# Eight rows of a first head from 8 by 8 sums, and the second head's choice among the first dots

## The chip, the core and the metric

The kernel runs on one core of a Trainium2 chip. TensorE (PE) multiplies matrices, VectorE (DVE) and ScalarE (ACT) compute on rows of 128 partitions, GpSimd (POOL) here asks for gathers by a list of row numbers, and SyncE (SP) asks for all other transfers. Sixteen DMA engines carry both. Each engine works through its own list of instructions in order and waits on semaphores where another's result is needed. The metric is the time of one execution on the device in microseconds, the median of the runs.

## What is computed

Two blocks follow each other on 256 tokens of width 1024 (and 256 context tokens in the first). The first has two layers. Each layer has a mixer (a gated MLP in chunks in layer 0, gated linear attention in layer 1), a layer norm, and then a mixture of experts, `peer_ffn`. The second block is dense. The change touches the mixture alone:

```python
q = (xb @ w_q).reshape(PEER_BLOCK, PEER_HEADS, 2, PEER_HALF)          # 8 heads
s = jnp.einsum('thpd,pkd->thpk', q, sub_keys)                         # two lists of 128 scores for a token and head
s1, i1 = lax.top_k(s[:, :, 0], PEER_TOPK)                             # the 16 best of each
s2, i2 = lax.top_k(s[:, :, 1], PEER_TOPK)
cand_s = s1[..., :, None] + s2[..., None, :]                          # 16 x 16 sums
top_s, pos = lax.top_k(cand_s, PEER_TOPK)                             # the 16 best sums
idx = i1 * PEER_NKEYS + i2  (at pos)
act = jax.nn.gelu(einsum('thkd,td->thk', u_tab[idx], xb)) * softmax(top_s)
out = einsum('thk,thkd->td', act, v_tab[idx])
```

The lists come out sorted. A sum of place i of one list and place j of the other has at least (i+1)(j+1) sums that are no smaller, itself among them; so the eight best sums lie among the first eight of either list.

## The kernel before

Tokens are handled in tiles of 128, one token a partition. `experts` is made twice. *Stage 1* is layer 0, four tiles (256 tokens, 256 context tokens), 8 heads each: 32 choices of 16, 512 rows. *Stage 2* is layer 1, two tiles, 256 rows. A "row" is one gather for all 128 tokens of a tile: 2048 floats from a table that holds u and v of an expert side by side.

For each row n, POOL asks for the gather (line 2027). DVE multiplies the u half with the token and sums it, a *dot* (line 2131). ACT applies Gelu (2162), multiplies by the softmax share (2168) and spreads the weight on a diagonal (2175). PE multiplies the diagonal with the v half and adds it to the tile's sum (line 86), and then counts `rows_used`. Eight rows are held (`ROW_RING = 8`): the request for row n waits until PE has used row n-8, and for a head's first row also until the head's row numbers are out (`places_set`). In stage 2 rows 4 to 7 lie where weights of the mixer before landed, so each also waits until PE has used those weights (`chunk_used`).

The row numbers of a head come from `pick`, some two dozen DVE instructions that depend on each other: maxima of either list, their indices, the 256 sums, their best sixteen, and then the decoding (shift, mask, compare with 0 to 15, multiply, reduce) to `place`. `pick` is a generator with 22 stops. The choices of heads 0 and 1 are made whole ahead of the first dot (`first_pick`); that of head g+2 is made in pieces among the dots of head g, two stops after each dot. After a choice ACT takes the Exp of its sums (`asked`), and DVE scales them to shares (`shares`); heads 0 and 1 share one load of ACT's Exp table, and each later head's Exp stands behind the last row of the head two before it.

In stage 1 the first half of the tokens has been through the mixer when the rows begin, and the second half goes through it *beside* the rows: after certain rows each engine does a piece of it. The first piece on DVE, right after dot 0, is the conditioned input (lines 620 and 622), which reads two rows of the modulation that SP loads into `u` (line 329) once PE has made all scores of the first half. In stage 2 the mixer's last products come ahead: DVE makes low halves of weights (line 1773, or 592 in stage 1) that PE needs for the split product, PE makes the queries and the scores, and ACT copies the scores out (line 1248, or 578 in stage 1) before it takes the first Exp.

Of the kernel before, what the change touches and what calls it, by code (L numbers as in the profile page):

```python
# [21 lines left out]
ALU = mybir.AluOpType  # L22
ACT = mybir.ActivationFunctionType
AX_X = mybir.AxisListType.X

P = 128
# [14 lines left out]
PEER_EXPERTS = PEER_KEYS * PEER_KEYS  # L41
# [213 lines left out]
def first_mix(k, sem, x, h, buf, given_landed, conditioned):  # L255
# [7 lines left out]
    H, K = PEER_HEADS, PEER_KEYS  # L263
    nc, given = k.nc, k.given
    V, S = nc.vector, nc.scalar
# [460 lines left out]
    def dve_first_picks(dve, first_pick):  # L726

        yield 143.5

        dve.wait_ge(copied[0], 1)  # L730
        first_pick(0)
        yield 164

        dve.wait_ge(copied[1], 4)
        first_pick(1)

    def vector(dve, step, s, first_pick):
        works = [dve_h1(dve, step, s), dve_v_norm(dve, step, s), dve_gates(dve, s), dve_rows(dve, step, s), dve_turns(dve, s),
# [26 lines left out]
def second_mix(k, sem, x, h, buf, before, chosen):  # L765
# [1027 lines left out]
    def vector(dve, step, first_pick):  # L1793
# [130 lines left out]
        first_pick(0)  # L1924
        low_part(dve, 26)
        low_part(dve, 27)
        first_pick(1)

        dve.wait_ge(copied, 2)

# [40 lines left out]
def chosen_sems(k, sem):  # L1971

    if not k.chosen:
        k.chosen.update({n: sem(n) for n in ("iota_set", "places_set", "rows_used", "dots_done", "exp_asked", "exp_done",
                                             "shares_set", "gelu_done", "weighed", "diag_set", "summed")})
    return k.chosen


def experts(k, sem, layer, tiles, h, scores, m):
# [9 lines left out]
    G = len(tiles) * H  # L1989
    V, S = k.nc.vector, k.nc.scalar  # L1990
    e = Kit()
    iota_set, places_set, rows_used, dots_done, exp_asked, exp_done, shares_set, gelu_done, weighed, diag_set, summed = [
        chosen_sems(k, sem)[n] for n in ("iota_set", "places_set", "rows_used", "dots_done", "exp_asked", "exp_done",
                                         "shares_set", "gelu_done", "weighed", "diag_set", "summed")]
    rows, diag = m.rows, m.diag
    (spare, s16, i16, i16f, cand, spare2, top, pos, part, partf, hot, found, row, iota, iotaf, place, less, share, total,
# [17 lines left out]
    def pool(pool, wait_picks_free, wait_row_free):  # L2014
        wait_picks_free(pool)
        k.nc.gpsimd.iota(iota[:, :], [[1, TK]], base=0, channel_multiplier=0).then_inc(iota_set, 1)
        for g in range(G):

            pool.wait_ge(places_set, first_head + g + 1)
            for c in range(TK):  # L2020
                n = g * TK + c
                if n < ROW_RING:
                    wait_row_free(pool, n)
                else:

                    pool.wait_ge(rows_used, first_row + n + 1 - ROW_RING)
                k.nc.gpsimd.indirect_dma_start(rows[:, n % ROW_RING, :], None, k.given["p_uv"],  # L2027
                                               bass.IndirectOffsetOnAxis(place[:, g % 4, c:c + 1], 0))\
                    .then_inc(landed(n), 16)

    def pick(dve, step, g):

        slot = g % 4
        half = [scores[:, (2 * g + p) * K:(2 * g + p + 1) * K] for p in range(2)]
        for p in range(2):
            step.mark(V.max(s16[:, p, 0:8], half[p]))
            yield
        for p in range(2):
            step.settle()
            step.mark(V.max_index(i16[:, p, 0:8], s16[:, p, 0:8], half[p]))  # L2040
            yield
            step.mark(V.match_replace(spare[:, p, :], s16[:, p, 0:8], half[p], LOWEST))
            yield
        for p in range(2):
            step.settle()
            step.mark(V.max(s16[:, p, 8:16], spare[:, p, :]))
            yield
        for p in range(2):
            step.settle()
            step.mark(V.max_index(i16[:, p, 8:16], s16[:, p, 8:16], spare[:, p, :]))  # L2050
            yield
        step.settle()
        step.mark(V.tensor_tensor(cand[:, :].rearrange("p (i j) -> p i j", i=TK),
                                  s16[:, 0, :].unsqueeze(2).to_broadcast([P, TK, TK]),
                                  s16[:, 1, :].unsqueeze(1).to_broadcast([P, TK, TK]), ALU.add))
        step.mark(V.tensor_copy(i16f[:, :, :], i16[:, :, :]))
        yield
        step.settle()
        step.mark(V.max(top[:, slot, 0:8], cand[:, :]))
        yield  # L2060
        step.settle()
        step.mark(V.max_index(pos[:, 0:8], top[:, slot, 0:8], cand[:, :]))
        step.mark(V.match_replace(spare2[:, :], top[:, slot, 0:8], cand[:, :], LOWEST))
        yield
        step.settle()
        step.mark(V.max(top[:, slot, 8:16], spare2[:, :]))
        step.mark(V.tensor_scalar(less[:, slot:slot + 1], top[:, slot, 0:1], -1.0, None, ALU.mult))
        yield
        step.settle()
        V.max_index(pos[:, 8:16], top[:, slot, 8:16], spare2[:, :]).then_inc(exp_asked, 1)  # L2070
        yield

        dve.wait_ge(exp_asked, first_head + g + 1)
        step.mark(V.tensor_scalar(part[:, 0, :], pos[:, :], 4, None, ALU.logical_shift_right))
        step.mark(V.tensor_scalar(part[:, 1, :], pos[:, :], 15, None, ALU.bitwise_and))
        yield
        step.settle()
        step.mark(V.tensor_copy(partf[:, :, :], part[:, :, :]))
        yield
        step.settle()  # L2080
        step.mark(V.tensor_tensor(hot[:, :, :, :].rearrange("p h n c -> p (h n) c"),
                                  partf[:, :, :].rearrange("p h n -> p (h n)").unsqueeze(2).to_broadcast([P, 2 * TK, TK]),
                                  iotaf[:, :].unsqueeze(1).to_broadcast([P, 2 * TK, TK]), ALU.is_equal))
        yield
        step.settle()
        step.mark(V.tensor_tensor(hot[:, :, :, :], hot[:, :, :, :],
                                  i16f[:, :, :].unsqueeze(2).to_broadcast([P, 2, TK, TK]), ALU.mult))
        yield
        step.settle()
        step.mark(V.tensor_reduce(found[:, :, :], hot[:, :, :, :], AX_X, ALU.add))  # L2090
        yield
        step.settle()
        step.mark(V.scalar_tensor_tensor(row[:, 0, :], found[:, 0, :], float(K), found[:, 1, :], ALU.mult, ALU.add))
        yield
        step.settle()
        step.mark(V.tensor_scalar(row[:, 1, :], row[:, 0, :], float(layer * PEER_EXPERTS), None, ALU.add))
        yield
        step.settle()
        V.tensor_copy(place[:, slot, :], row[:, 1, :]).then_inc(places_set, 1)

    def whole(picking):
        for _ in picking:
# [18 lines left out]

    def vector(dve, step, beside, aside):
        for g in range(G):
            picking = pick(dve, step, g + 2) if g + 2 < G else iter(())
            token = h[:, tiles[g // H], :]
            for c in range(TK):
                n = g * TK + c

                dve.wait_ge(landed(n), 16 * ((first_row + n) // ROW_RING + 1))
                u = rows[:, n % ROW_RING, 0:D]  # L2130
                V.tensor_tensor_reduce(u, u, token, 1.0, 0.0, ALU.mult, ALU.add,  # L2131
                                       dots[:, g % 4, c:c + 1]).then_inc(dots_done, 1)
                if n == 0:
                    shares(dve, step, 0)
                if c == 1 and g + 1 < G:
                    shares(dve, step, g + 1)
                next(picking, None)
                next(picking, None)
                aside(n)
            whole(picking)  # L2140
            beside(g)
# [11 lines left out]

    def scalar(act, beside, aside):
        asked(act, 0)
        asked(act, 1)
        for n in range(G * TK):
            g, c = n // TK, n % TK
            slot = g % 4

            act.wait_ge(dots_done, first_row + n + 1)
            S.activation(acted[:, slot, c:c + 1], dots[:, slot, c:c + 1], ACT.Gelu_apprx_tanh).then_inc(gelu_done, 1)  # L2162
            if c == 0:

                act.wait_ge(shares_set, first_head + g + 1)

            act.wait_ge(gelu_done, first_row + n + 1)
            S.activation(weight[:, slot, c:c + 1], acted[:, slot, c:c + 1], ACT.Copy, scale=share[:, slot, c:c + 1])\  # L2168
             .then_inc(weighed, 1)
            if n >= DIAG_RING:  # L2170

                act.wait_ge(rows_used, first_row + n + 1 - DIAG_RING)

            act.wait_ge(weighed, first_row + n + 1)
            S.activation(diag[:, n % DIAG_RING, :], k.ident[:, :], ACT.Copy, scale=weight[:, slot, c:c + 1])\  # L2175
             .then_inc(diag_set, 1)
            aside(n)
            if c == TK - 1 and g + 2 < G:
                asked(act, g + 2)
            if g % H == 0 and c == 4 and g > 0:  # L2180
                empty(act, g // H - 1)
            if c == TK - 1:
                beside(g)
# [1497 lines left out]
```

## Time and profile before

| what | value |
|---|---|
| median of three runs | 3667.59 us (3666.66 to 3668.65) |
| the profiled execution, its own time | 3666.47 us |
| its span, first to last instruction | 3664.5 us |
| PE busy | 3234.5 us, 88% of the span |
| DVE busy | 2545.0 us, 69% |
| ACT busy | 1772.2 us, 48% |
| POOL busy | 860.0 us, 23% |
| DMA moved | 1163.46 MB, 317 GB/s over the span |
| row gathers, first and last request | 217.2 and 2386.2 us |

The span has four parts. Up to 217 us weights of layer 0 come in and the first half of its tokens is mixed. From there to about 1612 us stage 1 runs. Then the mixer of layer 1 ends, with little traffic, and stage 2 runs from 1748 to about 2390 us. The rest is the second block. A timeline lists the instructions of one engine by start and duration; what stands in brackets is how long the engine idled before and what ended that. A table of windows gives each engine's busy time in a stretch, the clock granted to PE as a part of full speed, and the share of the DMA engines' time that was in use.

### The profile page before, as it was taken

What the parts mean: (1) busy time and instruction counts of PE and PEld (TensorE: products, weight loads), DVE (VectorE), ACT (ScalarE), POOL (GpSimd) and SP (SyncE); (2) the same over time, 40 slices, a digit from 0 to 9 for tenths busy, and PEclk for the clock granted to TensorE, in tenths of its full rate; (3) what the DMA queues carried; (4) which work ended last, traced back from release to release, by engine and by line L of the source; (5) the groups of instructions that cost most, each with busy time, mean ns of one, the idle gap of its engine ahead of it and who ended that gap; (6) DMA issues with size and microseconds to landing.
All of it is one profiled execution on the core that took longest, in us unless ns stands there. A gap on an engine that the chain in (4) does not pass through costs nothing. (4 is left out here: it accounts for less than half of the span.)

```text
span 3664.5 us, 38001 instructions
## 1 busy us (share of the span) xinstructions
PE 3234.5 (88%) x12740; PEld 2016.9 (55%) x12740; DVE 2545.0 (69%) x5132; ACT 1772.2 (48%) x3839; POOL 860.0 (23%) x778
## 2 busy tenths in 40 slices
PE   6878888887898889888877777789999999999998
PEld 3444444442354434446422222279877989987897
DVE  2577778867877787756777777578765658766665
ACT  2334454544564565544444444346464545555453
POOL 0024444444433444420444443400000000000000
PEclk8999999999999999999999999999999999999999
DMA  9979999999999999983999999966655556565554
GB/s 398 368 290 417 418 419 402 418 419 415 418 399 417 418 411 417 419 321 98 362 421 421 421 421 421 422 225 178 195 165 183 182 175 191 168 190 194 161 185 137
DMA packets 280771, 1163.46 MB, mean 317 GB/s; under 512 B 31192, under 2 KB 33752, under 8 KB 176128
## 3 DMA queue, kind: packets, MB, share of 16 engines
q0 software_dynamic: 110592, 805.36, 53.1%
q1 hardware_dynamic: 169600, 355.45, 29.4%
q8 instruction: 100, 1.64, 0.2%
q14 instruction: 95, 0.78, 0.1%
q10 hardware_dynamic: 384, 0.23, 0.0%
HBM read 1159.79 MB, written 1.15 MB: 317 GB/s over the span
## 5 line engine op out<-in xcount | busy, mean ns | idle before, releaser
L86 PE MATMUL psum<-rows,diag 128*128 128x512 f32 x3072 | 1486.9, 619 | 321.3 <-ACT diag L2175 318.9
L2131 DVE CUSTOM_DVE_ANT_0 rows<-rows,h 128x1024 f32<-128x1024 f32 x768 | 939.0, 1224 | 498.7 <-DMA rows<-in_p_uv,place 491.2
L86 PEld LDWEIGHTS psum<-rows,diag 128*128 128x128 f32 x3072 | 556.0, 193 | 1164.8 <-ACT diag L2175 677.8
L2027 POOL DMA_INDIRECT rows<-in_p_uv,place x768 | 856.0, 1115 | 1421.9 <-PE psum L86 1118.9
L2930 DVE TENSOR_TENSOR weights_low<-landing,weights_high 128x1024 fp32r<-128x1024 f32 x400 | 486.9, 1223 | 327.0 <-ACT weights_high L2877 324.2
L2877 ACT CAST weights_high<-landing 128x1024 fp32r<-128x1024 f32 x398 | 414.6, 1049 | 502.0 <-PE psum L86 344.2
L2162 ACT ACTIVATE acted<-dots 128x1 f32<-128x1 f32 x768 | 155.2, 202 | 930.2 <-DVE dots L2131 928.2
L86 PE MATMUL psum<-weights_high,hT_high 128*128 128x512 f32 x832 | 352.8, 424 | 15.7 <-DVE h L694 6.8
L2175 ACT ACTIVATE diag<-ident,weight 128x128 f32<-128x128 f32 x768 | 308.4, 402 | 71.5 <-PE psum L86 1.1
L86 PE MATMUL psum<-weights_high,hT_low 128*128 128x512 f32 x832 | 325.9, 392 | 0.0
L86 PE MATMUL psum<-weights_low,hT_high 128*128 128x512 f32 x832 | 325.7, 391 | 0.0
L2426 PE MATMUL psum<-hT_high,weights_high 128*128 128x256 f32 x1024 | 291.1, 284 | 2.6 <-DVE hT_low L2907 1.4
L2427 PE MATMUL psum<-hT_low,weights_high 128*128 128x256 f32 x1024 | 290.1, 283 | 0.0
L2428 PE MATMUL psum<-hT_high,weights_low 128*128 128x256 f32 x1024 | 290.0, 283 | 0.0
L2168 ACT ACTIVATE weight<-acted,share 128x1 f32<-128x1 f32 x768 | 226.2, 295 | 27.9
L86 PEld LDWEIGHTS psum<-weights_high,hT_high 128*128 128x128 f32 x832 | 157.3, 189 | 87.0 <-issue 25.9
L2426 PEld LDWEIGHTS psum<-hT_high,weights_high 128*128 128x128 f32 x1024 | 196.9, 192 | 4.7 <-issue 2.9
L2427 PEld LDWEIGHTS psum<-hT_low,weights_high 128*128 128x128 f32 x1024 | 196.9, 192 | 0.1
L2428 PEld LDWEIGHTS psum<-hT_high,weights_low 128*128 128x128 f32 x1024 | 196.9, 192 | 0.0
L86 PEld LDWEIGHTS psum<-weights_low,hT_high 128*128 128x128 f32 x832 | 157.4, 189 | 40.2 <-issue 11.3
L86 PEld LDWEIGHTS psum<-weights_high,hT_low 128*128 128x128 f32 x832 | 157.0, 189 | 34.2
L538 ACT CAST weights_high<-landing 128x512 fp32r<-128x512 f32 x128 | 78.2, 612 | 131.7 <-DMA landing<-in_a_w_in 70.9
(452 smaller groups left out, 3892.2 us busy)
## 6 DMA issues: line engine op xcount, KB each, us to landing
landing<-in_w_in SPq DMA_DIRECT2D x192, 512.0 KB, 3.9
landing<-in_w_ff SPq DMA_DIRECT2D x128, 512.0 KB, 4.4
landing<-in_w_mod SPq DMA_DIRECT2D x48, 1024.0 KB, 9.3
landing<-in_a_w_in SPq DMA_DIRECT2D x64, 256.0 KB
landing<-in_w_br SPq DMA_DIRECT2D x32, 512.0 KB, 4.2
rows<-in_p_uv,place POOLq DMA_INDIRECT x768
lat_landing<-in_b_w_in SPq DMA_DIRECT2D x48, 256.0 KB
landing<-in_a_w_out SPq DMA_DIRECT2D x32, 256.0 KB
```

Of the source, the lines that this page charges most:

```text
L86: return k.nc.tensor.matmul(out, lhsT, rhs, start=first, stop=last)
L538: S.copy(weights.high[:, n % SPLITS], landing[:, n % LANDING]).then_inc(chunk_high, 1)
L2027: k.nc.gpsimd.indirect_dma_start(rows[:, n % ROW_RING, :], None, k.given["p_uv"], bass.IndirectOffsetOnAxis(place[:, g % 4, c:c + 1], 0))\
L2131: V.tensor_tensor_reduce(u, u, token, 1.0, 0.0, ALU.mult, ALU.add, dots[:, g % 4, c:c + 1]).then_inc(dots_done, 1)
L2162: S.activation(acted[:, slot, c:c + 1], dots[:, slot, c:c + 1], ACT.Gelu_apprx_tanh).then_inc(gelu_done, 1)
L2168: S.activation(weight[:, slot, c:c + 1], acted[:, slot, c:c + 1], ACT.Copy, scale=share[:, slot, c:c + 1])\
L2175: S.activation(diag[:, n % DIAG_RING, :], k.ident[:, :], ACT.Copy, scale=weight[:, slot, c:c + 1])\
L2426: nc.tensor.matmul(to, mine.high, tokens.high, start=first, stop=False, skip_group_check=True)
L2427: nc.tensor.matmul(to, mine.high, tokens.low, start=False, stop=False, skip_group_check=True)
L2428: mm = nc.tensor.matmul(to, mine.low, tokens.high, start=False, stop=last, skip_group_check=True)
L2877: S.copy(weights.high[:, n % SPLITS], landing[:, n % LANDING]).then_inc(chunk_high, 1)
L2930: V.tensor_tensor(weights.low[:, n % SPLITS], landing[:, n % LANDING], weights.high[:, n % SPLITS].bitcast(F32), ALU.subtract).then_inc(ch ...
```

## The change

For head 0 of a stage alone, `pick` makes the 64 sums of the first eight by the first eight as soon as the first eight of each list and their indices are there, finds their best eight, decodes them with narrow instructions, writes eight places and counts a new semaphore, `early_set`. Then the choice goes on as before and writes only the last eight places. POOL waits for `early_set` ahead of row 0 and for `places_set` ahead of row 8. The choice of head 1 is no longer made ahead of the first dot: it goes in front of head 2's among the dots of head 0, with four stops after each dot instead of two. ACT takes the Exp of head 0 alone ahead of the rows and that of head 1 ahead of row 9, and DVE's shares of head 1 move from behind dot 1 to behind dot 12.

```diff
     def dve_first_picks(dve, first_pick):
...
         dve.wait_ge(copied[1], 4)
-        first_pick(1)
...
         first_pick(0)
         low_part(dve, 26)
         low_part(dve, 27)
-        first_pick(1)
...
     def pool(pool, wait_picks_free, wait_row_free):
...
         for g in range(G):
-
-            pool.wait_ge(places_set, first_head + g + 1)
+            if g > 0:
+
+                pool.wait_ge(places_set, first_head + g + 1)
             for c in range(TK):
                 n = g * TK + c
+                if n == 0:
+
+                    pool.wait_ge(early_set, layer + 1)
+                if n == 8:
+
+                    pool.wait_ge(places_set, first_head + 1)
...
             step.mark(V.max_index(i16[:, p, 0:8], s16[:, p, 0:8], half[p]))
             yield
+        if g == 0:
+            first_eight(step)
+        for p in range(2):
             step.mark(V.match_replace(spare[:, p, :], s16[:, p, 0:8], half[p], LOWEST))
             yield
...
-        V.tensor_copy(place[:, slot, :], row[:, 1, :]).then_inc(places_set, 1)
+        rest = slice(8 if g == 0 else 0, TK)
+        V.tensor_copy(place[:, slot, rest], row[:, 1, rest]).then_inc(places_set, 1)
+
+    def decode(step, count, bits):
+
+        few, wide = slice(0, count), [P, 2, count, count]
+        step.mark(V.tensor_scalar(part[:, 0, few], pos[:, few], bits, None, ALU.logical_shift_right))
+        step.mark(V.tensor_scalar(part[:, 1, few], pos[:, few], count - 1, None, ALU.bitwise_and))
+        step.settle()
+        step.mark(V.tensor_copy(partf[:, :, few], part[:, :, few]))
+        step.settle()
+        for p in range(2):
+            step.mark(V.tensor_tensor(hot[:, p, few, few], partf[:, p, few].unsqueeze(2).to_broadcast([P, count, count]),
+                                      iotaf[:, few].unsqueeze(1).to_broadcast([P, count, count]), ALU.is_equal))
+        step.settle()
+        for p in range(2):
+            step.mark(V.tensor_tensor(hot[:, p, few, few], hot[:, p, few, few],
+                                      i16f[:, p, few].unsqueeze(1).to_broadcast([P, count, count]), ALU.mult))
+        step.settle()
+        step.mark(V.tensor_reduce(found[:, :, few], hot[:, :, few, few], AX_X, ALU.add))
+        step.settle()
+        step.mark(V.scalar_tensor_tensor(row[:, 0, few], found[:, 0, few], float(K), found[:, 1, few], ALU.mult, ALU.add))
+        step.settle()
+        step.mark(V.tensor_scalar(row[:, 1, few], row[:, 0, few], float(layer * PEER_EXPERTS), None, ALU.add))
+        step.settle()
+
+    def first_eight(step):
+
+        step.settle()
+        few = cand[:, 0:64]
+        step.mark(V.tensor_tensor(few.rearrange("p (i j) -> p i j", i=8), s16[:, 0, 0:8].unsqueeze(2).to_broadcast([P, 8, 8]),
+                                  s16[:, 1, 0:8].unsqueeze(1).to_broadcast([P, 8, 8]), ALU.add))
+        step.mark(V.tensor_copy(i16f[:, :, 0:8], i16[:, :, 0:8]))
+        step.settle()
+        step.mark(V.max(top[:, 0, 0:8], few))
+        step.settle()
+        step.mark(V.max_index(pos[:, 0:8], top[:, 0, 0:8], few))
+        step.settle()
+        decode(step, 8, 3)
+        V.tensor_copy(place[:, 0, 0:8], row[:, 1, 0:8]).then_inc(early_set, 1)
...
         for g in range(G):
-            picking = pick(dve, step, g + 2) if g + 2 < G else iter(())
+            heads = (1, 2) if g == 0 else (g + 2,) if g + 2 < G else ()
+            picking = (done for head in heads for done in pick(dve, step, head))
...
-                if c == 1 and g + 1 < G:
+                if c == (12 if g == 0 else 1) and g + 1 < G:
                     shares(dve, step, g + 1)
-                next(picking, None)
-                next(picking, None)
+                for _ in range(2 * len(heads)):
+                    next(picking, None)
...
         asked(act, 0)
-        asked(act, 1)
         for n in range(G * TK):
...
+            if n == 9:
+                asked(act, 1)
```

On DVE, the beginning of head 0's choice in stage 1 before; `s` are the best scores, `i` their indices, `spare` the list without its first eight:

```order
L2110 CAST iotaf<-iota__43 128x16
L2036 MAX s_31<-scores 128x8 x2
L2040 MAX_INDEX i_32<-s_31,scores 128x8
L2042 MATCH_REPLACE spare<-s_31,scores 128x128
L2040 MAX_INDEX i_32<-s_31,scores 128x8
L2042 MATCH_REPLACE spare<-s_31,scores 128x128
```

The same place now, with the end of the narrow part; `place` with 8 elements is what POOL waits for first:

```order
L2157 CAST iotaf<-iota__43 128x16
L2041 MAX s_31<-scores 128x8 x2
L2045 MAX_INDEX i_32<-s_31,scores 128x8 x2
L2137 TENSOR_TENSOR cand<-s_31 128x64
L2139 CAST i16f<-i_32 128x2x8
L2141 MAX top<-cand 128x8
...
L2128 SCALAR_TENSOR_TENSOR row<-found 128x8
L2130 TENSOR_SCALAR row<-row 128x8
L2146 CAST place<-row 128x8
L2050 MATCH_REPLACE spare<-s_31,scores 128x128 x2
L2054 MAX s_31<-spare 128x8 x2
```

Fifteen instructions now stand between the first indices and the replacement, and all of the old choice stands behind them.

On DVE at the start of stage 2 before: the low halves that PE waits for, the choice of head 1 (from its MAX to its CAST into `place`), and the first dots (line 2131):

```order
L1773 TENSOR_TENSOR low_109<-landing,high_108 128x1024
L1773 TENSOR_TENSOR low_111<-landing,high_110 128x1024
L2036 MAX s_31<-scores 128x8 x2
...
L2099 CAST place<-row 128x16
L2131 ISA rows,dots<-rows,h 128x1024
L2131 ISA dots 128x1
L2118 RECIPROCAL inverse<-total 128x1
L2120 TENSOR_SCALAR share<-share,inverse 128x16
L2036 MAX s_31<-scores 128x8 x2
L2131 ISA rows,dots<-rows,h 128x1024
L2131 ISA dots 128x1
L2118 RECIPROCAL inverse<-total 128x1
L2120 TENSOR_SCALAR share<-share,inverse 128x16
```

The same place now, where a dot is line 2179 and shares are 2165 and 2167:

```order
L1772 TENSOR_TENSOR low_109<-landing,high_108 128x1024
L1772 TENSOR_TENSOR low_111<-landing,high_110 128x1024
L2179 ISA rows,dots<-rows,h 128x1024
L2179 ISA dots 128x1
L2165 RECIPROCAL inverse<-total 128x1
L2167 TENSOR_SCALAR share<-share,inverse 128x16
L2041 MAX s_31<-scores 128x8 x2
L2045 MAX_INDEX i_32<-s_31,scores 128x8 x2
L2179 ISA rows,dots<-rows,h 128x1024
L2179 ISA dots 128x1
L2050 MATCH_REPLACE spare<-s_31,scores 128x128 x2
L2054 MAX s_31<-spare 128x8 x2
```

The choice of head 1 has gone from between the low halves and dot 0 to behind the first shares, and its pieces after each dot are twice as long.

On ACT at the start of stage 1's rows before (line 2146 is the Exp, 2162 the Gelu of a dot):

```order
L2146 ACT_TABLE_LOAD
L2146 ACTIVATE share,total<-top,less 128x16 x2
L2162 ACT_TABLE_LOAD
L2162 ACTIVATE acted<-dots 128x1
L2168 ACTIVATE weight<-acted,share 128x1
L2175 ACTIVATE diag<-ident,weight 128x128
```

The same place now (2194 and 2211), and the rows about the second Exp:

```order
L2194 ACT_TABLE_LOAD
L2194 ACTIVATE share,total<-top,less 128x16
L2211 ACT_TABLE_LOAD
L2211 ACTIVATE acted<-dots 128x1
L2217 ACTIVATE weight<-acted,share 128x1
L2224 ACTIVATE diag<-ident,weight 128x128
...
L2224 ACTIVATE diag<-ident,weight 128x128
L2194 ACT_TABLE_LOAD
L2194 ACTIVATE share,total<-top,less 128x16
L2211 ACT_TABLE_LOAD
L2211 ACTIVATE acted<-dots 128x1
```

One Exp has left the first table load and has a load of its own behind row 8, with another load of the Gelu table behind it.

## Rows read from the trace of the kernel before

**Rows 1.** Page, DMA queues: packets, MB, share of 16 engines; row gathers are q0.

```profile
q0 software_dynamic: 110592, 805.36, 53.1%
```

**Rows 2.** Windows: us; PE, PEld, DVE, ACT, POOL busy; PE clock, DMA share, GB/s.

```profile
216.00:220.00 4.00, 1.69 (x12) 1.49 (x12) 2.03 (x6) 0.68 (x2) 2.21 (x2) 1.00 0.17 33
...
400.00:800.00 400.00, 352.60 (x1049) 178.58 (x1048) 311.29 (x737) 194.50 (x545) 171.27 (x148) 0.97 1.01 415
...
1800.00:2200.00 400.00, 314.09 (x640) 111.99 (x638) 285.10 (x710) 174.60 (x522) 165.63 (x160) 0.99 1.01 421
```

**Rows 3.** Timeline of POOL, row requests: start, us, count, idle before and its end.

```profile
217.23 1.27 POOL L2027 DMA_INDIRECT rows<-in_p_uv,place  x1 [213.41 <-DVE place L2099]
...
240.88 1.19 POOL L2027 DMA_INDIRECT rows<-in_p_uv,place  x1 [13.69 <-PE psum L86]
...
271.45 1.79 POOL L2027 DMA_INDIRECT rows<-in_p_uv,place  x1 [0.50 <-PE psum L86]
...
1748.27 1.67 POOL L2027 DMA_INDIRECT rows<-in_p_uv,place  x1 [41.56 <-DVE place L2099]
...
1774.80 1.33 POOL L2027 DMA_INDIRECT rows<-in_p_uv,place  x1 [12.86 <-PE psum L86]
```

**Rows 4.** Timeline of DVE, first head's choice of stage 1.

```profile
207.43 0.48 DVE L2036 MAX8 s<-scores 128x8 f32<-128x128 f32 x2
...
210.70 0.42 DVE L2053 TENSOR_TENSOR cand<-s 128x256 f32<-128x256 f32 x1
...
214.18 0.69 DVE L2081 TENSOR_TENSOR hot<-partf,iotaf 128x512 f32<-128x512 f32 x1
...
216.77 0.17 DVE L2099 CAST place<-row 128x16 uint32<-128x16 f32 x1
...
216.85 0.68 DVE L592 TENSOR_TENSOR weights_low<-landing,weights_high 128x512 fp32r<-128x512 f32 x1
```

**Rows 5.** Timeline of PE: products that waited, three places of DVE or ACT.

```profile
217.59 0.39 PE L494 MATMUL psum<-hT_high,weights_high 128*128 128x256 f32 x1 [1.72 <-DVE weights_low L592]
...
1626.59 0.50 PE L86 MATMUL psum<-high,ctxT_high 128*128 128x512 f32 x1 [2.73 <-DVE low L1773]
...
1749.18 0.50 PE L86 MATMUL psum<-high,ctxT_high 128*128 128x512 f32 x1 [1.05 <-DVE low L1773]
...
1770.77 19.40 PE L86 MATMUL psum<-rows,diag 128*128 128x512 f32 x40 [5.11 <-ACT diag L2175]
```

**Rows 6.** Timeline of DVE, start of stage 2.

```profile
1747.91 2.35 DVE L1773 TENSOR_TENSOR low<-landing,high 128x1024 fp32r<-128x1024 f32 x2
...
1768.03 0.16 DVE L2118 RECIPROCAL inverse<-total 128x1 f32<-128x1 f32 x1 [7.12 <-ACT share L2146]
...
1768.77 1.21 DVE L2131 CUSTOM_DVE_ANT_0 rows<-rows,h 128x1024 f32<-128x1024 f32 x1
...
1789.07 1.23 DVE L2131 CUSTOM_DVE_ANT_0 rows<-rows,h 128x1024 f32<-128x1024 f32 x1 [0.86 <-DMA rows<-in_p_uv,place]
```

**Rows 7.** Windows, one microsecond behind the PE wait of 1626.59.

```profile
1628.00:1629.00 1.00, 1.00 (x4) 0.73 (x3) 0.96 (x3) 0.00 (x0) 0.00 (x0) 0.51 0.77 254
```

**Rows 8.** Timeline of ACT, table load of stage 2's first Exp.

```profile
1766.30 1.28 ACT L2146 ACT_TABLE_LOAD   x1
```

**Rows 9.** Timeline of DVE, stage 1 behind its first choice.

```profile
225.01 0.49 DVE L2036 MAX8 s<-scores 128x8 f32<-128x128 f32 x2 [0.79 <-ACT scores L578]
...
234.44 1.22 DVE L2131 CUSTOM_DVE_ANT_0 rows<-rows,h 128x1024 f32<-128x1024 f32 x1
...
237.05 1.22 DVE L620 SCALAR_TENSOR_TENSOR h<-u,x 128x1024 f32<-128x1024 f32 x1 [0.65 <-DMA u<-modulation]
...
240.05 1.22 DVE L2131 CUSTOM_DVE_ANT_0 rows<-rows,h 128x1024 f32<-128x1024 f32 x1
...
285.13 1.23 DVE L2131 CUSTOM_DVE_ANT_0 rows<-rows,h 128x1024 f32<-128x1024 f32 x1 [1.20 <-DMA rows<-in_p_uv,place]
```

**Rows 10.** Timeline of SP's queue, the modulation rows of stage 1.

```profile
224.38 1.34 SPq L329 DMA_DIRECT2D u<-modulation  x2
```

More of the change, by code:

```diff
@@ L1973, in chosen_sems @@
     if not k.chosen:
-        k.chosen.update({n: sem(n) for n in ("iota_set", "places_set", "rows_used", "dots_done", "exp_asked", "exp_done",
+        k.chosen.update({n: sem(n) for n in ("iota_set", "early_set", "places_set", "rows_used", "dots_done", "exp_asked", "exp_done",
                                              "shares_set", "gelu_done", "weighed", "diag_set", "summed")})
@@ L1991, in experts @@
     e = Kit()
-    iota_set, places_set, rows_used, dots_done, exp_asked, exp_done, shares_set, gelu_done, weighed, diag_set, summed = [
-        chosen_sems(k, sem)[n] for n in ("iota_set", "places_set", "rows_used", "dots_done", "exp_asked", "exp_done",
+    iota_set, early_set, places_set, rows_used, dots_done, exp_asked, exp_done, shares_set, gelu_done, weighed, diag_set, summed = [
+        chosen_sems(k, sem)[n] for n in ("iota_set", "early_set", "places_set", "rows_used", "dots_done", "exp_asked", "exp_done",
                                          "shares_set", "gelu_done", "weighed", "diag_set", "summed")]
```

## The prediction

> **What bounds the kernel now.** I read the windows of the DMA and the queue table first, then the two places where the stream of expert rows starts, engine by engine. An expert stage asks for 512 rows (stage 1, from 217 us) or 256 rows (stage 2, from 1748 us). One row brings 805.36 MB / 768 = 1.049 MB [rows 1], and at the 421 GB/s of stage 2's middle that is 2.49 us [rows 2]. The DMA engines are busy all the time in the middle of both stages (share 1.01) while the vector engine (DVE) is busy 311 of 400 and 285 of 400 us [rows 2]. So a stage ends when its bytes have come through: its end moves only by the time in which the DMA idles inside it. Eight rows are held; request n+8 goes out when TensorE (PE) has used row n. The start is therefore what is to be gained. Stage 1's first request leaves at 217.23, behind the first head's choice on DVE, and its bytes flow from about 219.3, since the window 216 to 220 has 0.17 of 4 us, which is 2.1 us after the request [rows 2, 3]. Stage 2's leaves at 1748.27.
>
> **The early choice.** It adds 15 short DVE instructions. At the price of 16 elements (0.17) that is 2.55 us; if the eight wider ones cost as much as 256 elements (0.42), 4.5 us [rows 4]. They have 64 or 128 elements; between 0.17, 0.42 and 0.69 for 16, 256 and 512, that is near 0.22 and 0.29, and each dependent step adds about 0.03. I take 3.0 us, nearer the narrow price. The two maxima end at 207.91 and two indices at no more than 0.42 each end by 208.7; the early places are out near 211.7 instead of 216.77 [rows 4]. **Gain in each stage, taken alone: 5.1 us** of DMA time. (Swapping the order of index and replacement inside the choice has the same instructions: nothing.)
>
> **What the 3.0 us push back.** DVE is in order, and the rest of the first choice now ends 3.0 us later. Behind it stand the low halves of weights, for which PE already waits: 1.72 us at 217.59 in stage 1 and 1.05 us at 1749.18 in stage 2 [rows 4, 5, 6]. These waits become 4.7 and 4.0 us, so PE's last products before the experts start 3.0 us later. Worse, PE cools. At 1626.59 a wait of 2.73 us [rows 5] was followed by a granted clock of 0.51 in the window from 1628 [rows 7], the lower of its two levels (1.2 of 2.4 GHz). A stretch of about 3.5 us at half clock loses some 1.7 us; the bound below is zero (1.05 and 1.72 us of waiting cost none that is seen), the one above 3.5. I take 1.7: the chain behind is **4.7 us later in both stages**. What this chain carries differs.
>
> **Stage 2.** PE's products give the scores, ScalarE (ACT) copies them, and only then loads its table for the first head's Exp at 1766.30 [rows 8]. Dot 0 was long done; DVE waited 7.12 us for that Exp, until 1768.03, and PE took row 0 at 1770.77 [rows 5, 6]. All this is 4.7 us later, so row 8 is asked for at 1779.5 instead of 1774.80 [rows 3]. The six rows asked for early come earlier and the engine then runs dry: rows 6 and 7 lie where weights lay and wait for the same PE chain. Before, the DMA was busy up to row 11, which landed at 1789.0, when DVE stopped waiting for it [rows 6]. After, row 8 lands 2.1 + 2.5 after its request, at 1784.1, and row 11 at 1791.6: **2.6 us later**. Without the clock it is 0.9 later, with twice the clock's loss 4.3. The 5.1 us are thus used up in idle time between the first eight rows and the ninth.
>
> **The second head among the first dots.** Alone, a choice costs 234.44 - 225.01 = 9.4 us [rows 9]. Between dots it costs less: from dot 1 at 1768.77 to dot 11 at 1789.07 there are 20.3 us, less 0.86 of waiting and ten dots of 1.22, so 7.2, plus 0.48 for the maxima before [rows 4, 6], some 7.7. I take 8.5, as four steps in a row hide less than two. In stage 2 DVE stood idle for 7.12 us before; now it stands idle for longer and then has two choices among twelve dots. Dot 1 comes 4.7 us later and behind two steps more, near 1774. Dot 9 comes 22 us after it (eight dots of 1.22 and 12 us of steps, some 32 of the 44), at 1796, so request 17 leaves near 1800.5 and lands at 1805; by DMA time alone it lands at 1791.6 + 6 x 2.49 = 1806.5. So this hides, by 1.5 us; at 9.4 us each it hides by less than nothing, a loss of up to 2. The second head's places are ready at dot 5, long before its first request, which needs dot 8.
>
> The second Exp moves too: one more load of the Exp table and one more of the Gelu table, 1.28 us each [rows 8], between row 8 and row 9. ACT reaches that point while DVE still works on dot 9, so 0 to 0.8 us. The Trainium skill (ScalarE: Activation LUTs, What ACT_TABLE_LOAD costs) speaks against this split: it tells to group calls by table set and counts about 2.66 us a switch with its drain; by that the two loads would be 5.3 us and not 2.6. The trace has 1.28 and shows no drain of its own, so I keep the row.
>
> **Stage 1.** Dot 0 no longer waits for the second choice. It came at 234.44; now it follows the score copies, at about 225.0 + 4.7 = 229.7 [rows 9]. But right behind dot 0 stands other work on DVE, the first sum of the second half of the tokens (line 620), which reads two rows of the modulation into `u`. SP asks for them at 224.38, when the scores are done [rows 10], and DVE took them at 237.05 after 0.65 us of waiting [rows 9]. The request moves to 229.1. With 12.7 us again it would land at 241.8; with nothing in its way, 4.6 us, at 233.7. I take 237.5: the eight early rows need 20 us from 214.2, and `u`'s 1 MB comes in among them. So dot 1 comes at about 240.5 as before (240.05), and DVE, which was to gain 9.4 us, idles some 6 us. The second choice, 8.5 us less the 1.3 done beside dot 0, still lies ahead and pushes dot 11 to about 9 us behind (7.7 plus 0.5 plus ACT's 0.8). There was slack: request 19 left at 271.45 and DVE got the row at 285.13 [rows 3, 9], 13.7 us where 4.6 are needed on an idle engine. 271.45 + 9 + 4.6 = 285.05. **Stage 1 comes out even**; I count 0.5 us lost, between 4 gained and 5 lost. The 5.1 us gained at the start go into DMA idle time before row 19.
>
> **Sum.** 0.5 + 2.6 = 3.1 us more. The profiled execution took 3666.5 us (its span 3664.5), 1.1 under the median of 3667.6; on it the sum gives 3669.6, on the median 3670.7. The rest, from 2387 us on, is PE's work behind the last row and moves along.
>
> **Rivals.** (a) *The early requests pay in full*: the DMA never runs dry and both stages end 5.1 us earlier, 3657.4. For it: the share of 1.01 in both stages. Against: the ninth request of stage 2 hangs on a PE chain that gets later, not earlier. (b) *`u` comes in early*, by 4 us: the modulation rows are not held up by rows already queued. Then dot 1 and all behind it come 4 us earlier, stage 1 gains 3.5, stage 2 loses 2.6: 3666.7. For it: only a quarter of the early rows is still to come when `u` is asked for (229.1 is 14.9 us after 214.2, of 20). Against: 12.7 us in the trace. The Trainium skill (DMA: Bandwidth & Descriptors, Queues, rings and completion order) says that each DMA engine takes turns between queues packet by packet; by that `u` would land after some 2 MB, 5 us, near 234, which is this rival. The 12.7 us before do not look like even turns. (c) *Slower: the rows run dry behind the doubled choices.* Place: dots 1 to 11 of both stages. Each choice costs the full 9.4 us, `u` takes 12.7 us again and the half clock lasts past one stretch. Price: stage 1 0.5 + 4.3 for `u` and about 1 for the steps, less a rest of slack, 5; stage 2 4.3 and 2, some 6; 3678.6. It decides once dot 11 of stage 1 is more than 9 us behind, which is exactly where I see it. (d) *No early request*: something else holds the queue on POOL until the full places. Then only the 3.0 us and the clock are paid, in stage 2 alone since stage 1's slack covers them: 3672.3. Nothing in the trace speaks for it: POOL had waited 213.41 us for the places [rows 3].
>
> **How the numbers follow.** Forecast 0.51, (a) 0.06, (b) 0.20, (c) 0.20, (d) 0.03. A difference under 0.2% (7.3 us) can't be told from none. Faster by more: (a) and 0.01 of (b), 0.07. Slower by more: 0.18 of (c), 0.05 of the forecast's upper end (a loss of 5 in each stage), 0.23. Same: 0.70. The range runs from 3662, stage 1's best case with stage 2 even, to 3680, a little above (c); outside lie (a) and some of (c).
>
> **What would show it.** First requests near 212.1 and 1743.1. PE waits of 4 to 5 us before the low halves and a granted clock of 0.5 behind them. Exp of stage 2 near 1771 by the old clock, the DMA idle for 5 to 7 us between row 7 and row 8. In stage 1 DVE idle for several us on `u`, and requests 17 to 20 with no queue before them. It is wrong if the ninth request of stage 2 is not later, or if the DMA stays full in 230 to 280 us: then the gain stands and I have missed it.

## The result and the profile after

The changed kernel takes 3681.45 us (median of 6 runs, 3677.28 to 3682.87); the kernel before takes 3667.38 beside it. The ratio is 1.0038, its 95% interval 1.0028 to 1.0048: 14.1 us slower. The forecast was 3.1 us slower, and the range ended at 3680.0. The profiled run, the fastest of the six, took 3677.28 us (its span is 3675.5), so its trace shows 11.0 us of the loss (spans) and leaves some 3 of the 14.1 unplaced.

The first reading is where the requests go. The timeline of POOL after has rows 0, 8, 9 and 19 of stage 1, then rows 0, 6 and 8 of stage 2 (start, us, count, idle before and its end; it answers to [rows 3]).

```profile
212.34 1.09 POOL L2032 DMA_INDIRECT rows<-in_p_uv,place  x1 [208.52 <-DVE place L2146]
...
239.88 1.85 POOL L2032 DMA_INDIRECT rows<-in_p_uv,place  x1 [17.46 <-PE psum L86]
249.03 0.94 POOL L2032 DMA_INDIRECT rows<-in_p_uv,place  x1 [7.30 <-PE psum L86]
...
282.84 1.65 POOL L2032 DMA_INDIRECT rows<-in_p_uv,place  x1 [0.30 <-issue]
...
1748.38 0.94 POOL L2032 DMA_INDIRECT rows<-in_p_uv,place  x1 [36.47 <-DVE place L2146]
...
1769.61 0.93 POOL L2032 DMA_INDIRECT rows<-in_p_uv,place  x1 [13.78 <-PE psum L86]
...
1784.96 1.71 POOL L2032 DMA_INDIRECT rows<-in_p_uv,place  x1 [13.06 <-PE psum L86]
```

Stage 1's first choice begins 0.2 us later than before (207.54, before 207.35) and stage 2's 5.2 us later (1743.59, before 1738.38); here and below that is taken off, so that times count from the stage's first choice. Row 0 is asked for 5.1 us earlier in both stages, as intended. But row 8 of stage 2 comes 5.0 us *later* (1784.96 - 5.2 against 1774.80), and row 19 of stage 1 11.2 us later. What the earlier requests won is gone after six rows in stage 2 (row 6 is 4.8 us late) and after nine in stage 1 (row 8 is still 1.2 us early, row 9 2.6 us late).

The timeline of DVE after, in stage 1 (answers to [rows 4, 9]): the early places, the last places, the low half that PE waits for, dot 0, the first sum of the second half, dots 1 and 11.

```profile
211.88 0.17 DVE L2146 CAST place<-row 128x8 uint32<-128x8 f32 x1
...
220.30 0.17 DVE L2108 CAST place<-row 128x8 uint32<-128x8 f32 x1
220.38 0.68 DVE L592 TENSOR_TENSOR weights_low<-landing,weights_high 128x512 fp32r<-128x512 f32 x1
...
231.36 1.23 DVE L2179 CUSTOM_DVE_ANT_0 rows<-rows,h 128x1024 f32<-128x1024 f32 x1 [0.87 <-ACT scores L578]
...
239.70 1.22 DVE L620 SCALAR_TENSOR_TENSOR h<-u,x 128x1024 f32<-128x1024 f32 x1 [5.01 <-DMA u<-modulation]
...
242.70 1.22 DVE L2179 CUSTOM_DVE_ANT_0 rows<-rows,h 128x1024 f32<-128x1024 f32 x1
...
277.80 1.22 DVE L2179 CUSTOM_DVE_ANT_0 rows<-rows,h 128x1024 f32<-128x1024 f32 x1
```

Dot 0 is 3.3 us earlier than before, dot 1 2.5 us later, dot 11 11.1 us later: DVE idles 5.01 us on `u` and then falls behind with two choices. Dot 11 before:

```profile
266.55 1.22 DVE L2131 CUSTOM_DVE_ANT_0 rows<-rows,h 128x1024 f32<-128x1024 f32 x1
```

The timeline of PE after, the two waits that the early choice lengthens, and the key products behind the first (answers to [rows 5]).

```profile
221.12 0.58 PE L494 MATMUL psum<-hT_high,weights_high 128*128 128x256 f32 x1 [5.05 <-DVE weights_low L592]
...
225.21 5.49 PE L86 MATMUL psum<-keys,u 128*128 128x256 f32 x16 [1.16 <-ACT u L567]
...
1757.54 0.57 PE L86 MATMUL psum<-high,ctxT_high 128*128 128x512 f32 x1 [4.21 <-DVE low L1772]
```

The key products before:

```profile
220.44 3.91 PE L86 MATMUL psum<-keys,u 128*128 128x256 f32 x16 [1.16 <-ACT u L567]
```

The windows after (columns as in [rows 2]): stage 1's start, the two stretches that hold its loss, and the stretch in front of row 8 of stage 2.

```profile
220.00:224.00 4.00, 2.88 (x12) 2.64 (x12) 1.59 (x5) 0.00 (x0) 1.87 (x2) 0.50 1.01 414
224.00:228.00 4.00, 2.84 (x8) 2.25 (x8) 0.68 (x1) 1.07 (x2) 0.00 (x0) 0.50 1.01 426
...
212.00:240.00 28.00, 16.17 (x67) 11.75 (x65) 13.51 (x46) 7.00 (x13) 8.06 (x9) 0.76 0.92 364
240.00:290.00 50.00, 36.40 (x90) 16.60 (x91) 47.37 (x123) 24.15 (x63) 16.94 (x15) 0.86 0.85 306
290.00:340.00 50.00, 45.78 (x125) 22.65 (x123) 36.98 (x95) 25.54 (x74) 21.98 (x20) 1.00 1.02 418
...
1776.00:1780.00 4.00, 0.00 (x0) 0.00 (x0) 1.91 (x9) 3.82 (x8) 0.00 (x0) 0.79 0.66 174
1780.00:1784.00 4.00, 3.56 (x5) 1.52 (x6) 3.86 (x15) 2.04 (x7) 0.00 (x0) 0.50 0.01 4
1784.00:1788.00 4.00, 4.00 (x10) 1.79 (x9) 3.86 (x16) 0.95 (x4) 2.65 (x2) 0.86 0.21 35
```

The same two stretches of stage 1 before, for the count of bytes:

```profile
212.00:240.00 28.00, 12.65 (x65) 9.21 (x63) 20.80 (x65) 7.21 (x15) 7.83 (x8) 0.80 0.73 287
240.00:290.00 50.00, 44.76 (x121) 21.24 (x121) 43.06 (x109) 26.39 (x75) 24.61 (x20) 0.94 1.02 416
```

Up to 240 the changed kernel has moved (364 - 287) x 28 us = 2.2 MB more, which is the early request. From 240 to 290 it moves (416 - 306) x 50 = 5.5 MB less. Net 3.3 MB short, 8.0 us at 418 GB/s; the dots of rows 22 to 35 are 7.4 to 7.8 us late, the last one of the stage 6.3. DVE, busy 47.4 of the 50 us, sets the pace there: a request waits until PE has used an older row, and PE waits for that row's dot.

### The profile page after: what moved, and what is told of

The parts are those of the page before. It is cut to its first block and busy times, and to the rows that moved or that the text cites. A ratio compares the mean times of both kernels' runs of the same rounds, so it can differ in the third digit from the quotient of the medians.

```text
span 3675.5 us, 38040 instructions
## 1 busy us (share of the span) xinstructions
PE 3242.3 (88%) x12740; PEld 2019.8 (55%) x12740; DVE 2554.8 (70%) x5164; ACT 1777.0 (48%) x3843; POOL 863.5 (23%) x778
```

## The experiments

Each profiled run is cut in three: stage 1 from its first choice to the clearing of the mixer's tiles on POOL (1621.19 us before), the mixer to stage 2's first choice, and stage 2 to its last request (1413.8, 117.2 and 647.9 us before). The mixer, which nothing here touches, differs by up to 1.5 us, so less than that is not read from one stage. The ratio is of medians, the stages are of one run each. The profiled runs of the change and of the change with low halves first lie 4.2 and 3.3 us under their medians, so their rows leave some 3 us unplaced; that of the early choice with low halves first lies 2.1 us above its own.

| kernel | ratio to before, 95% interval | stage 1 | mixer | stage 2 |
|---|---|---|---|---|
| the change | 1.0038 [1.0028, 1.0048] | +6.3 | -1.3 | +6.5 |
| early choice alone | 1.0031 [1.0019, 1.0043] | +3.7 | 0.0 | +7.1 |
| the same, first request late | 1.0026 [1.0014, 1.0037] | +4.2 | -0.5 | +6.6 |
| second choice among dots alone | 1.0022 [1.0013, 1.0031] | +6.2 | 0.0 | +1.1 |
| the change, low halves first | 1.0013 [1.0004, 1.0022] | +2.5 | -1.4 | +0.4 |
| early choice, low halves first | 0.9996 [0.9987, 1.0005] | -0.6 | -1.5 | +0.6 |
| three dots ahead, no early choice | 0.9999 [0.9990, 1.0008] | -0.1 | -1.5 | +0.2 |
| three dots ahead and early choice | 0.9978 [0.9969, 0.9987] | -4.3 | -0.7 | -4.1 |

**The two halves of the change.** The diffs are against the changed kernel. First the early choice alone: the second choice, its Exp and its shares go back to where they stood.

```diff
         low_part(dve, 27)
+        first_pick(1)
...
-            heads = (1, 2) if g == 0 else (g + 2,) if g + 2 < G else ()
+            heads = (g + 2,) if g + 2 < G else ()
```

> The early eight rows alone; the second head's choice is made whole ahead of the first dot again, with its Exp beside the first. Theory A (the loss comes from the 3 us of the early choice that stand in front of PE's low halves, and from the lower clock behind): most of the loss stays, the time is 6 to 12 us above before, row 8 of stage 2 is asked for about 5 us late. Theory B (the loss comes from two choices among the first dots): the time is between 4 us below before and 3 us above.

Then the other half: the choice of head 1 among the dots, without the early choice.

```diff
-                if n == 0:
-
-                    pool.wait_ge(early_set, layer + 1)
-                if n == 8:
-
-                    pool.wait_ge(places_set, first_head + 1)
...
             yield
-        if g == 0:
-            first_eight(step)
         for p in range(2):
...
-        rest = slice(8 if g == 0 else 0, TK)
+        rest = slice(0, TK)
```

> The second head's choice among the first dots alone; the first head's sixteen places come out together as before. Theory A: within 3 us of before, since PE's low halves come when they came, dot 1 of stage 1 waits for the modulation rows as before, and the rows in the ring cover the lag. Theory B: 6 to 14 us above before, with dots 9 to 12 of stage 1 some 8 us late and the DMA idle at places before row 20.

The first took 3676.31 us, the second 3673.52 (before 3666.07 for both): 10.2 and 7.5 us slower. The one lies in theory A's range, the other in theory B's: either theory holds a part. Stage 2's loss belongs to the early choice (+7.1 of it, +1.1 for the other); stage 1's belongs mostly to the choice among the dots (+6.2, the early choice +3.7). In stage 1 they overlap: together +6.3, not +9.9. In the first run PE waits 4.23 us in stage 2 and all behind is late by about one amount: the first Exp by 5.3 us, dots 2 to 9 by 5.5, dots 13 to 35 by 5.6 to 5.7; in stage 1 its row 8 is asked for 6.5 us late, and from 240 to 290 the DMA moves 337 GB/s where it moved 416. In the second run PE's waits are those of before (1.72 and 1.05), dot 0 of stage 1, at 224.07, comes 9.4 us earlier, and it buys nothing, since the next piece of DVE's list waits for `u`:

```profile
224.07 1.27 DVE L2170 CUSTOM_DVE_ANT_0 rows<-rows,h 128x1024 f32<-128x1024 f32 x1 [0.79 <-ACT scores L578]
...
236.39 1.22 DVE L620 SCALAR_TENSOR_TENSOR h<-u,x 128x1024 f32<-128x1024 f32 x1 [8.99 <-DMA u<-modulation]
```

**Does the earlier request buy anything?** This run is the early choice alone with one more edit: POOL waits for all sixteen places again.

```diff
                 if n == 0:
 
-                    pool.wait_ge(early_set, layer + 1)
+                    pool.wait_ge(places_set, first_head + 1)
```

> The early choice alone, as in the run before it, but the first request waits for the full places again, so the 3.0 us of narrow work and what they push back stay and the 5.1 us earlier request goes. If the earlier request bought nothing there, since the ring of eight rows ran empty before row 8 either way, this takes the same as the early choice alone: 3674 to 3678, about +10 on before, with row 8 of stage 2 requested at the same time and less idle time of the DMA in front of it. If the request did buy its 5.1 us in one of the stages or in both, this is 5 to 10 us slower still: 3681 to 3686.

It took 3676.65 us (before 3666.64): 10.0 us slower, the same as the early choice alone (10.2), as the first of the two expectations has it. POOL there, in stage 2: rows 0 and 8 asked for.

```profile
1754.65 1.68 POOL L2034 DMA_INDIRECT rows<-in_p_uv,place  x1 [44.71 <-DVE place L2110]
...
1783.89 0.97 POOL L2034 DMA_INDIRECT rows<-in_p_uv,place  x1 [13.35 <-PE psum L86]
```

DVE there, dot 11:

```profile
1798.18 1.23 DVE L2181 CUSTOM_DVE_ANT_0 rows<-rows,h 128x1024 f32<-128x1024 f32 x1 [0.89 <-DMA rows<-in_p_uv,place]
```

With the early request, row 8 on POOL, and then dot 11 on DVE:

```profile
1784.20 0.96 POOL L2034 DMA_INDIRECT rows<-in_p_uv,place  x1 [13.36 <-PE psum L86]
```

```profile
1798.77 1.23 DVE L2181 CUSTOM_DVE_ANT_0 rows<-rows,h 128x1024 f32<-128x1024 f32 x1 [0.92 <-DMA rows<-in_p_uv,place]
```

The first stage-2 choice starts 0.3 us apart in the two (1741.62 and 1741.94). Row 0 is asked for 8 us apart (1746.73 with the early request), row 8 and dot 11 come at the same time. The windows (columns as in [rows 2]) around row 8's request, with the early request and then without:

```profile
1768.00:1788.00 20.00, 14.21 (x42) 7.97 (x41) 10.86 (x34) 12.06 (x30) 4.03 (x5) 0.83 0.51 154
```

```profile
1768.00:1788.00 20.00, 14.22 (x41) 7.84 (x40) 11.17 (x37) 12.15 (x31) 4.33 (x5) 0.83 0.90 340
```

A share of 0.51 instead of 0.90 over 20 us is 7.8 us. In that order the whole gain is idle time of the DMA, most of it in front of row 8, which waits until row 0 is used.

**Low halves first.** The first choice stops behind its early eight places, the low halves come next, and the rest of the choice goes behind them. So what stands ahead of the low halves is the short first part of the choice, less than before. First with the second choice among the dots, as in the change:

```diff
         first_pick(0)
         low_part(dve, 26)
         low_part(dve, 27)
+        first_pick(-1)
...
             first_eight(step)
+            yield
...
-        whole(pick(dve, step, g))
+            e.begun = pick(dve, step, 0)
+            for _ in range(5):
+                next(e.begun)
+        elif g < 0:
+            whole(e.begun)
+        else:
+            whole(pick(dve, step, g))
```

> The changed kernel, but the rest of the first choice stands behind the low halves (and in stage 1 behind the score copy) that it delayed. Theory A: the loss goes; 2 us above before to 6 us below. Theory B: the loss stays, 5 to 12 us above before, because the two choices still lie among the first dots; PE waits less than 1 us for the low halves either way and its clock stays up there.

Then with the second choice back in front of dot 0:

> Early eight rows, low halves ahead of the rest of the first choice, second head's choice whole ahead of the first dot as before. Both theories: the best of these, 2 to 8 us below before; rows are asked for 5 us early and nothing that PE or ACT wait for is later. If it is not below before, the early request itself buys nothing: the DMA then idles between row 7 and row 8 for what it gained.

They took 3670.45 and 3664.46 (before 3666.07): 4.4 us slower, between the ranges of both theories, and 1.6 us faster, short of the 2 to 8 expected. PE's waits on low halves are gone from both (its longest before the scores of stage 2 is 0.68 us), and with them stage 2's loss: +0.4 and +0.6. Against the early choice alone the second is 11.9 us faster (3664.46 for 3676.31), and the two differ in this place alone. So that loss was the place of the early choice and not its length. But the second of the two asks for row 0 5.1 us earlier in both stages and can't be told from the kernel before. Its windows (columns as in [rows 2]) in front of stage 2's row 8, asked for at 1774.25:

```profile
1768.00:1772.00 4.00, 2.27 (x3) 1.17 (x4) 3.93 (x16) 2.82 (x10) 0.00 (x0) 0.50 1.00 309
1772.00:1776.00 4.00, 4.00 (x8) 1.62 (x7) 3.93 (x11) 2.11 (x7) 1.42 (x2) 0.75 0.05 3
```

The same stretch before, which was full:

```profile
1768.00:1772.00 4.00, 1.23 (x2) 0.74 (x3) 3.90 (x16) 3.26 (x9) 0.00 (x0) 0.50 1.01 415
1772.00:1776.00 4.00, 4.00 (x7) 1.64 (x7) 3.93 (x14) 2.38 (x9) 1.21 (x1) 0.65 1.02 402
```

The gain has become a hole, 4 us in which the DMA idles.

**Freeing the ninth request.** If row 8 is the limit, row 0 must be used earlier. Dots 0 to 2 go ahead of the second choice (which stays whole, behind dot 2, with DVE's pieces of the second half behind it). In stage 2 ACT takes the first Exp, Gelu and weight in the 4.9 us in which it waits for PE, ahead of its last score copies; the diagonal stays behind them, since its tile lies on low halves that PE still reads.

```diff
+                if n < AHEAD_DOTS:
+                    if n == AHEAD_DOTS - 1:
+                        whole(pick(dve, step, 1))
+                        for late in range(AHEAD_DOTS):
+                            aside(late)
+                    continue
...
         copy_scores(act, 1)
+        scalar_first(act)
         take_rows(3)
```

Without the early choice:

> The same without the early choice: the first choice whole and ahead of the low halves as in the kernel before, first requests at the times of before, but dots 0 to 2 ahead of the second choice and the first Exp of stage 2 ahead of the last score copies. If early requests and an early ninth request pay only together, this gains less than the run with both: by the idle time between row 7 and row 8 that the kernel before has, 2 to 5 us (3662 to 3665). If the early request pays nothing even with the ninth freed, this is as fast as the run with both.

With it, low halves first:

> Early requests with the low halves ahead of the rest of the first choice, as in the fastest order so far, and now the ninth request is freed as well: dots 0 to 2 stand ahead of the second head's choice (which is whole again, behind dot 2), and in stage 2 ACT takes the first Exp, the first Gelu and the first weight in the 4.9 us in which it waits for PE, ahead of its last score copies. If the early requests were lost because the ninth request hangs on the use of row 0, rows 8 to 10 are now asked for some 8 us earlier in both stages (near 1766 to 1769 instead of 1774 to 1778 in stage 2, near 232 to 236 instead of 243 to 250 in stage 1), the DMA idles no more between row 7 and row 8, and the stages end 3 and 6 us earlier: 3655 to 3660. If the start of the rows doesn't set a stage's end at all, it stays where the order before it was: 3663 to 3667.

They took 3666.20 and 3659.01 us (before 3666.64). The first missed the 2 to 5 us that it was expected to gain, the second lies in its range. Neither the early request alone (0.9996) nor the early ninth alone (0.9999) gains what can be told; both together gain 0.22%. The timeline of POOL in stage 2 of the last kernel has rows 0, 7, 8 and 10:

```profile
1739.42 0.95 POOL L2037 DMA_INDIRECT rows<-in_p_uv,place  x1 [36.47 <-DVE place L2152]
...
1756.41 0.94 POOL L2037 DMA_INDIRECT rows<-in_p_uv,place  x1 [0.30 <-issue]
1764.35 1.00 POOL L2037 DMA_INDIRECT rows<-in_p_uv,place  x1 [7.00 <-PE psum L86]
...
1767.28 0.94 POOL L2037 DMA_INDIRECT rows<-in_p_uv,place  x1 [0.69 <-issue]
```

Its windows where the hole was:

```profile
1764.00:1768.00 4.00, 3.01 (x8) 0.98 (x6) 3.86 (x10) 3.05 (x7) 2.66 (x3) 1.00 1.10 332
1768.00:1772.00 4.00, 3.93 (x9) 1.69 (x10) 3.93 (x15) 1.81 (x7) 1.39 (x2) 1.00 1.04 402
```

And ACT's first Exp and Gelu table loads, which before came behind the score copies [rows 8]:

```profile
1750.79 1.28 ACT L2212 ACT_TABLE_LOAD   x1
...
1752.51 1.28 ACT L2239 ACT_TABLE_LOAD   x1
```

Its stage starts 3.75 us earlier than before, and counted from there row 0 is 5.1 and row 8 6.7 us earlier, the DMA runs on at a share of 1.0 and more, and the dots of rows 25 to 35 are 5.4 to 5.5 us early. In the kernel with dots ahead alone row 8 came 5.9 us earlier too, but the DMA was full there before, with no idle time to fill, so the row only waited in the queue. The last kernel is faster than both the kernel before and the changed one.

## Why the prediction failed

**The early choice, right.** 3.0 us of work (taken: 3.0) and a request 5.1 us earlier (5.1).

**What it pushes back, right in kind, the clock undersized in stage 1.** The low halves come 3.3 and 3.2 us later, PE's waits are 5.05 and 4.21 us (4.7 and 4.0). The granted clock was 0.50, the lower of its two levels, from 220 to 228, so that the key products took 5.49 us for 3.91. SP asked for `u` at 230.73, 6.2 us later than before: 3.3 for the choice and 2.9 for the clock, where 1.7 was taken. In stage 2 the first Exp's load, at 1776.26, is 4.8 later: 1.6 for the clock.

**Stage 2, the step that failed is row 11's landing.** Row 8 was asked for 5.0 us late (4.7): right. By the shares the DMA idled 8.5 us from 1776 to 1788 (5 to 7): right in kind, a little more. The rest of the sum put row 11 at 2.1 + 4 x 2.49 = 12.1 us behind row 8's request, which left 2.2 us of slack. With the early choice alone it took 14.6 us to the dot (1784.20 to 1798.77), and before, with no hole at all, 14.3 (1774.80 to 1789.07). The 421 GB/s of the stage's middle was the wrong row. With the early choice alone, in windows in which no other queue moved anything, the gathers behind row 8's request brought less at a like share of the engines:

```profile
1788.00:1792.00 4.00, 4.00 (x10) 1.71 (x9) 3.93 (x15) 1.80 (x6) 3.23 (x3) 1.00 1.06 377
1792.00:1796.00 4.00, 4.00 (x11) 1.82 (x10) 3.78 (x8) 1.80 (x6) 3.39 (x3) 1.00 0.91 363
```

At 370 GB/s four rows take 11.3 us for 10.0, about 1.4 of the 2.5 us by which the sum fell short; the rest lies between request and dot and was not split further. The kernel before was slow behind its row 7 too:

```profile
1776.00:1780.00 4.00, 4.00 (x11) 1.75 (x10) 3.93 (x12) 1.97 (x7) 2.87 (x3) 1.00 1.08 303
1780.00:1784.00 4.00, 4.00 (x11) 1.71 (x9) 3.93 (x12) 1.54 (x6) 2.30 (x3) 1.00 0.97 352
```

In the first of these, 1783 short packets of SP's queue took 25.1% of the engines' time for 0.06 MB; in the second the gathers were alone.

So there was no slack, and the delay went through whole: +7.1 alone and +6.5 in the change, not 2.6. The doubled choices were said to hide in stage 2, and they do: +1.1 alone, less than is read from one stage. In the change they put dot 11 13.0 us late, but from dot 17 on the dots are 5.2 us late, the delay of row 8 (6.6 from one late row, 36, on).

**Stage 1, the step that failed is "comes out even".** It had two parts. The lag at dot 11 was a little small: 11.1 us for 9, since `u` was asked for 1.4 us later than taken and used at 239.70, 9.0 us after the request (8.4 taken). By the Trainium skill (DMA: Bandwidth & Descriptors, Queues, rings and completion order) each DMA engine takes turns between its queues packet by packet. The trace before agrees, against the prediction's reading: from 228 to 236, while `u` came in among rows, the queue of the gathers (q0) and that of SP (q1) moved about as many packets.

```profile
q0 software_dynamic: 286, 2.08, 63.8%
q1 hardware_dynamic: 273, 1.03, 31.6%
```

But SP's packets brought half the bytes, and from 224 to 228, right behind its request, SP's queue moved none. The 5 us of rival (b) took even turns for even bytes and left out those 4 us; with both, the 12.7 us of before fit even turns (4 us, then 3.1 MB at 389 GB/s, 8 us). After the change SP's queue again moved nothing from 230 to 234, but then the early rows were nearly through (the gathers brought 0.44 of the 2.22 MB from 234 to 240), and it took 9.0. The larger error was the slack of row 19. From request to dot there were 13.7 us where an idle DMA needs 4.6, and the 9.1 us between were booked as free. They were not slack of the stage: they were the queue that kept the DMA full. The loads of the second half's weights hang on the same DVE, which makes their low halves, so what is asked for late is not rows alone: SP's six loads that went out from 248.49 on before started at 254.23. When DVE came 11.1 us late, the queue ran dry, 5.5 MB were missed (4.0 of rows, 1.4 of these loads), and only 3.4 of the 11.1 us were absorbed by row 24. From 290 to 340 the share is 1.02 in both kernels, and with full engines little is caught up: 7.7 us became 6.3 by the end of the stage.

**The rivals.** The measured time lies where the chances had 0.23 (slower by more than 7.3 us). Rival (c), 3678.6, came nearest in total and in its stage 1 (5 for 6.3, through the doubled choice and a late `u`, though `u` took 9.0 us from its request and not (c)'s 12.7). Its stage 2 was right by accident: 6 us for 6.5, but from the early choice in front of PE's low halves, not from the doubled choices. Its condition, dot 11 more than 9 us behind, was put where the forecast itself saw the value, and still it got a chance of 0.20 against 0.51. Rivals (a), (b) and (d) fell: the DMA ran dry, `u` came late, the request did leave early.

What was right and carried the argument is that the gain turns into idle time before the ninth request; the run with both changes of order shows that it was there to be had. How much of the loss the slower clock alone makes was read from the traces and not tried by itself.

## What to carry to other kernels

An earlier first request pays only as far as the second round of the eight held rows comes earlier too: look for who frees the first slot before counting the gain, and move both or neither. Where the DMA is full for the rest of a stage, most of a hole is lost for good (8.0 us of bytes missed, 6.3 us lost in stage 1); a row's long wait in a queue is what keeps the engines full and is not slack to spend. New work in an in-order engine belongs behind what another engine already waits for, even where it is short.

## What the hardware showed

A busy share of about 1.0 is no measure of the rate: gathers alone moved 352 GB/s at 0.97 (before, 1780 to 1784) and 377 at 1.06 (early choice alone, 1788 to 1792), and 421 GB/s at 1.01 in the middle of the stage, so the price of a row has to come from bytes in its own stretch. A window can also be shared with short packets: 0.06 MB of them took a quarter of the engines' time from 1776 to 1780 before. Two queues that took turns packet by packet split the bytes by the size of their packets: 2.08 and 1.03 MB for 286 and 273 packets. In the changed kernel PE's granted clock was 0.80 in the window in which it waited (216 to 220), 0.50, the lower of its two levels (1.2 of 2.4 GHz), in the two behind it, and 0.92 in the fourth.
